# Latent attention with two head pairs scored together, rope products on four row groups, outputs taken out per item

## The diff under test

- `MLA_ITEMS` takes two pairs side by side: for each group of two pairs and each block, first one pair, then the other, so that items n and n + 1 (n even) have the same width.
- Scores are issued only at even n, for both items: four nope matmuls (two on each half of the rows) into banks 0 to 3, then four rope matmuls, one on each group of 32 rows. All four banks have to be emptied first.
- `QN` and `KN` have four buffers. Keys and queries of two pairs are made ahead of the loop; the second group's rope queries come at n = 1, their rotation at n = 3, keys at n = 1 and 5, queries at n = 3 and 5. They go through banks 4 and 5, which the turns use, instead of bank 7.
- Outputs of two items go into columns 0 to 255 of bank 6 or 7 in turn and are taken out by ACT and DVE at every odd n, eight times a layer instead of four.

```diff
-            S("mla_w_uq_2", (l,), 0, 3, [("c", 96 * h + 64, 32) for h in range(4 * g, 4 * g + 4)], (7,))
+            S("mla_w_uq_2", (l,), 0, 3, [("c", 96 * h + 64, 32) for h in range(4 * g, 4 * g + 4)], (4 if g else 7,))
...
-            S("mla_w_ukv_2", (l,), 0, 2, [("c", 128 * h, 64) for h in (2 * j, 2 * j + 1)], (7 if j else 5,))
-            S("mla_w_uq_2", (l,), 0, 3, [("c", 96 * h, 64) for h in (2 * j, 2 * j + 1)], (7,))
+            S("mla_w_ukv_2", (l,), 0, 2, [("c", 128 * h, 64) for h in (2 * j, 2 * j + 1)], ((5, 6, 5, 4)[j],))
+            S("mla_w_uq_2", (l,), 0, 3, [("c", 96 * h, 64) for h in (2 * j, 2 * j + 1)], ((7, 5, 5, 5)[j],))
...
-    MLA_ITEMS = [(j, i) for j in range(4) for i in range(4)]
+    MLA_ITEMS = [(2 * g + j, i) for g in range(2) for i in range(4) for j in range(2)]
+
+    def m_out_bank(n):
+        return 6 + n // 2 % 2
...
-                rotate(4 if g == 0 else 7, ("mq", l, g), PM, QR[g], ("mraw", l, g))
+                rotate(4, ("mq", l, g), PM, QR[g], ("mraw", l, g))
...
-                ps = [bank(2 * (n % 2) + b, ("am", l, n, b)) for b in range(2)]
-                q.wait_ge(("mqn", l, j), ("mkn", l, j), ("mq", l, j // 2), ("kr", l))
-                for b in range(2):
-                    r = slice(64 * b, 64 * b + 64)
-                    e.matmul(ps[b][:, 0:w], QN[j % 2][r, own], KN[j % 2][r, 0:w], start=True, stop=False, skip_group_check=True)
-                for b in range(2):
-                    r = slice(64 * (j % 2) + 32 * b, 64 * (j % 2) + 32 * b + 32)
+                ps = [bank(b, ("am", l, n + b // 2, b % 2)) for b in range(4)]
+                q.wait_ge(("mqn", l, j), ("mkn", l, j), ("mqn", l, j + 1), ("mkn", l, j + 1), ("mq", l, j // 2), ("kr", l))
+                for b in range(4):
+                    r = slice(64 * (b % 2), 64 * (b % 2) + 64)
+                    e.matmul(ps[b][:, 0:w], QN[j + b // 2][r, own], KN[j + b // 2][r, 0:w], start=True, stop=False,
+                             skip_group_check=True)
+                for b in range(4):
+                    r = slice(32 * b, 32 * b + 32)
                     m = e.matmul(ps[b][:, 0:w], QR[j // 2][r, own], KR[r, 0:w], start=False, stop=True, skip_group_check=True)
                 m.then_inc(q.did("as", l, n))
+                q.note("as", l, n + 1)
...
-                o = bank(6, ("aol", f"mla{l}", j)) if i == 0 else PS[6]
+                o = PS[m_out_bank(n)] if n % 2 else bank(m_out_bank(n), ("mlow", l, n + 1))
...
-                if n < 16:
+                if n < 16 and n % 2 == 0:
                     m_scores(n)
...
             def m_values(n):
-                j, i = MLA_ITEMS[n]
-                if i == 3:
+                if n % 2:
                     q.wait_ge(("av", l, n), *f2)
-                    e.activation(YS[0].hi[:, j, :], PS[6], ACT.Copy).then_inc(q.did("aoh", f"mla{l}", j))
+                    e.activation(m_both(YS[0].hi, n), m_outs(n), ACT.Copy).then_inc(q.did("mhigh", l, n))
```

More of the change, by code:

```diff
@@ L1488, in pe_program @@
             next(rope, None)
-            m_keys()
-            m_queries()
+            for _ in range(2):
+                m_keys()
+                m_queries()
             rope = m_rope(1)
             for n in range(16 + 3):
-                if n < 16:
+                if n < 16 and n % 2 == 0:
                     m_scores(n)
@@ L1500, in pe_program @@
                     m_values(n - 3)
-                j, i = divmod(n, 4)
-                if n in (0, 3):
+                if n in (1, 3):
                     next(rope, None)
-                if j < 3 and i == 1:
+                if n in (1, 5):
                     m_keys()
-                if j < 3 and i == 2:
+                if n in (3, 5):
                     m_queries()
@@ L2405, in m_rope @@
                 q.wait_ge(("mm", i), *f2)
-                e.activation(QR[g], PS[7], ACT.Copy, scale=96.0 ** -0.5).then_inc(q.did("ev", i, 0))
+                e.activation(QR[g], PS[plan[i][6][0]], ACT.Copy, scale=96.0 ** -0.5).then_inc(q.did("ev", i, 0))
                 q.note("mraw", l, g)
@@ L2410, in m_queries @@
                 i = chunk("mla_w_uq_2")
-                q.wait_ge(("mm", i), *(f2 if j < 2 else [("as", l, 4 * j - 5)]))
-                e.activation(QN[j % 2], PS[7], ACT.Copy, scale=96.0 ** -0.5).then_inc(q.did("ev", i, 0))
+                q.wait_ge(("mm", i), *f2)
+                e.activation(QN[j], PS[plan[i][6][0]], ACT.Copy, scale=96.0 ** -0.5).then_inc(q.did("ev", i, 0))
                 q.note("mqn", l, j)
@@ L2444, in sb_keys @@
                 q.wait_ge(("mm", i), *([("sbs", l, j - 2, 2)] if j > 1 else f if j else [("as", l, 15)]))
-                e.activation(KS[j % 2], PS[7], ACT.Copy).then_inc(q.did("ev", i, 0))
+                e.activation(KS[j % 2], PS[plan[i][6][0]], ACT.Copy).then_inc(q.did("ev", i, 0))
                 q.note("sbk", l, j)
@@ L2453, in act_program @@
                 q.note("vm", l, ti)
-            chunk("mla_w_ukv_2")
-            m_queries(0)
+            for j in range(2):
+                chunk("mla_w_ukv_2")
+                m_queries(j)
             for n in range(16 + 4):
@@ L2468, in act_program @@
                     sb_keys(0)
-                j, i = divmod(n, 4)
-                if n == 0:
+                if n == 1:
                     m_rope(1)
-                if j < 3 and i == 1:
+                if n in (1, 5):
                     chunk("mla_w_ukv_2")
-                if j < 3 and i == 2:
-                    m_queries(j + 1)
+                if n in (3, 5):
+                    m_queries((n + 1) // 2)
             q.note(f"end_mla{l}", "act")
@@ L3480, in m_values @@
             def m_values(n):
[L3481 to L3485, removed]
+                if n % 2:
+                    q.wait_ge(("mhigh", l, n))
+                    e.tensor_tensor(m_both(YS[0].lo, n), m_outs(n), m_both(YS[0].hi, n).bitcast(F32), ALU.subtract
+                                    ).then_inc(q.did("mlow", l, n))
+                    for j in (2 * (n // 8), 2 * (n // 8) + 1):
+                        q.note("aol", f"mla{l}", j)
             rope = m_rope(0)
@@ L3490, in dve_program @@
             next(rope, None)
-            m_keys(0)
-            chunk("mla_w_uq_2")
+            for j in range(2):
+                m_keys(j)
+                chunk("mla_w_uq_2")
             rope = m_rope(1)
@@ L3502, in dve_program @@
                     chunk("w_in_2")
[L3503 to L3509, removed]
                 if n == 1:
@@ L3513, in dve_program @@
                     b_rest(7)
+                if n in (1, 3):
+                    next(rope, None)
+                if n in (1, 5):
+                    m_keys((n + 1) // 2 + (n == 1))
+                if n in (3, 5):
+                    chunk("mla_w_uq_2")
             q.note(f"end_mla{l}", "dve")
```

26 lines of the change are left out of this document (16 added, 10 removed).

## What the kernel has to compute

```python
for l in range(DEPTH):
    h = rmsnorm(x, norm_mix_g[l])
    proj = h @ w_in[l]
...
    q = (rmsnorm(c_q, ...) @ mla_w_uq[l]).reshape(B, S, 8, 64 + 32)
    kv = (rmsnorm(c_kv, ...) @ mla_w_ukv[l]).reshape(B, S, 8, 64 + 64)
    k_rot = broadcast(apply_rope(k_pe), 8 heads)
    q_a = concat([q[..., :64], apply_rope(q[..., 64:])])
    k_a = concat([kv[..., :64], k_rot])
    y_a = causal_softmax_attention(q_a, k_a, kv[..., 64:], 96 ** -0.5)
    y_b = stick_breaking_attention(...)
    y_c = retention(...)
...
# causal_softmax_attention, for each block of 128 queries (4 of them):
    s = q[start:end] . k[:end] * scale, masked
    outs.append(softmax(s) . v[:end])
```

## The kernel as it stood

| what | value |
|---|---|
| median of 3 runs | 3651.04 us (3649.74 to 3657.98) |
| the profiled execution's own time | 3659.8 us |
| span of that execution | 3658.0 us |
| mean granted TensorE clock | 0.992 |
| busy: PE, DVE, ACT, POOL | 98%, 52%, 42%, 10% |

### Its profile

How to read it: one execution, slowest core, us unless ns; L and a number is a source line. 1 busy time by engine, 2 the same in 40 slices (tenths; PEclk the granted TensorE clock), 3 DMA queues, 4 the chain that set the end, 5 groups by cost and what they waited for, 6 DMA issues and landing times.

```text
span 3658.0 us, 45706 instructions
## 1 busy us (share of the span) xinstructions
PE 3576.7 (98%) x18504; PEld 3006.5 (82%) x18504; DVE 1909.7 (52%) x3069; ACT 1528.2 (42%) x2584; POOL 383.0 (10%) x305
## 2 busy tenths in 40 slices
PE   8999999999999999999999999999999999999999
PEld 6898889999989777888767778888886777888887
DVE  4738797666666365445655443433346544343333
ACT  4246544444452473333458332332335744234232
POOL 0000032222210000000100010110100001011011
PEclk8999999999999999999999999999999999999999
DMA  6510241222235232233211223332321122332222
GB/s 254 173 53 1 87 150 58 70 69 70 67 132 169 67 116 91 89 102 97 80 54 48 90 85 96 103 98 92 99 91 54 47 82 80 95 107 92 98 93 86
DMA packets 112531, 337.13 MB, mean 92 GB/s; under 512 B 11840, under 2 KB 29120, under 8 KB 111808
## 3 DMA queue, kind: packets, MB, share of 16 engines
q1 hardware_dynamic: 103824, 301.70, 25.7%
q10 hardware_dynamic: 8496, 32.51, 2.5%
HBM read 330.49 MB, written 2.10 MB: 91 GB/s over the span
## 4 chain that ended last, share of the span: by engine, by line
PE 83%; DVE 6%; ACT 3%; issue 1%; ACTq 0%; DVEq 0%
PE ps L808 53%; PE ps L1172 8%; PE ps L1224 5%; PE ps L861 4%; PE ps L844 2%; PE ps L1539 1%; PE ps L1336 1%; PE ps L1327 1%; PE ps L1348 1%; PE ps L1078 1%; PE ps L1580 1%; PE ps L1010 1%; PE ps L1553 1%; PE ps L1403 1%; PE ps L1051 0%
## 5 line engine op out<-in xcount | busy, mean ns | idle before, releaser
L2694 DVE TENSOR_TENSOR wlo<-raw,whi 128x1024 fp32r<-128x1024 f32 (+3 forms) x583 | 621.6, 1069 | 644.5 <-ACT whi L1695 644.3
L1695 ACT ACTIVATE whi<-raw 128x1024 fp32r<-128x1024 f32 (+3 forms) x583 | 524.4, 902 | 723.5 <-PE ps L808 435.9
L808 PE MATMUL ps<-bh,whi 128*128 128x512 f32 x1248 | 495.1, 397 | 0.1
L808 PE MATMUL ps<-bh,wlo 128*128 128x512 f32 x1248 | 486.2, 390 | 0.5 <-DVE wlo L2694 0.5
L808 PE MATMUL ps<-bl,whi 128*128 128x512 f32 x1248 | 486.1, 390 | 0.0
L808 PEld LDWEIGHTS ps<-bh,whi 128*128 128x128 f32 x1248 | 234.6, 188 | 58.3 <-issue 7.6
L808 PEld LDWEIGHTS ps<-bl,whi 128*128 128x128 f32 x1248 | 234.7, 188 | 50.1 <-issue 2.9
L808 PEld LDWEIGHTS ps<-bh,wlo 128*128 128x128 f32 x1248 | 234.4, 188 | 50.4 <-DVE wlo L2694 1.0
L808 PE MATMUL ps<-ah,whi 128*128 128x384 f32 (+1 forms) x768 | 252.5, 369 | 7.7 <-DVE mod L2754 5.2
L808 PE MATMUL ps<-ah,wlo 128*128 128x384 f32 (+1 forms) x768 | 248.3, 364 | 0.5 <-DVE wlo L2694 0.5
L808 PE MATMUL ps<-al,whi 128*128 128x384 f32 (+1 forms) x768 | 248.3, 364 | 0.0
(11 more groups left out here) (481 smaller groups left out, 7457.0 us busy)
## 6 DMA issues: line engine op xcount, KB each, us to landing
raw<-weights_d SPq DMA_DIRECT2D x431, 512.0 KB, 3.5
aw<-ada_d ACTq DMA_DIRECT2D x56, 512.0 KB, 4.0
aw<-ada_d SPq DMA_DIRECT2D x40, 512.0 KB, 8.2
raw<-weights_d SPq DMA_DIRECT2D x80, 256.0 KB, 2.6
raw<-weights_d SPq DMA_DIRECT2D x44, 192.0 KB, 2.3
x<-nab_d SPq DMA_DIRECT2D x24, 256.0 KB, 2.7
x<-x_t_d SPq DMA_DIRECT2D x4, 1024.0 KB, 5.7
dt<-rtab_d SPq DMA_DIRECT2D x16, 256.0 KB, 2.9
```

What stands on the lines that cost most here:

```text
L808: m = e.matmul(p[:, 0:n], tiles(w, i)[:, k, :], xs[:, x0 + k, c0:c0 + n], start=pi == 0 and k == 0 and ti == 0, stop=i == job and k == kt ...
L1695: e.activation(flat(WHI, key), src, ACT.Copy).then_inc(q.did("hi", key))
L2694: e.tensor_tensor(flat(WLO, key), src, flat(WHI, key).bitcast(F32), ALU.subtract).then_inc(q.did("lo", key))
```

## Measured

The kernel needs nearly the same time, 0.34% more.

The changed kernel takes 3665.65 us (median of 8 runs, 3663.38 to 3669.38) against 3653.93 us for the kernel before (8 runs, 3649.74 to 3659.31): a ratio of 1.0034, 95% interval 1.0025 to 1.0044. It is slower, by 11.7 us; forecast were 17.7, and the time lies in the range.

What follows compares the result with a forecast made beforehand. TensorE (PE), issuing matmuls or standing still, was taken to bound the kernel. Per layer 12.6 us of waits less 8.3 saved gave +8.6 in all; clock falls +9.1; 3651.0 plus 17.7 made 3669, range 3655 to 3682.

Steps and rivals of the forecast that it cites:

- the law: Attention loop: second turn waits for ACT's copies behind two exponentials, 1.90 to 2.82 us after the score block; sum 7.8.
- Score banks: Next scores at n=8, 12, 14 wait for DVE's odd-item reductions, queued behind yal: +2.4 us a layer.
- Shared banks: Rotation at n=3, keys and queries at n=5 wait for ACT to empty banks 4 and 5: +4.3 us a layer.
- Tail: Wait of 1.7 us at the stage's end grows by .4, as the last two items come together.
- Rival A: Waits come but the clock holds: 3660 us, down to 3646 where the two estimated waits are smaller; chance .18.
- Saving: PE saves 8.3 us a layer: nope blocks 1.6, rope blocks 5.9, fewer weight matmul blocks between attention blocks .8.
- rival C: Four rope products on four row groups run two by two, losing 4.3 us a layer of saving: 3677; chance .12.
- law of blocks: Price of a nope or rope block on PE, start to start: .2 us fixed and .215 per 128 columns.
- Net of the waits and the saving: Per layer of the latent attention, added waits of 12.6 us less 8.3 saved: +4.3, before the clock.
- The clock: PE's clock falls to its lower level after long standing: 4 falls a layer at 1.3 us each, +9.1 in all.
- The signs named ahead: Rope block 1.06 us, turn waits about 9.5 a layer, new waits some 13 together, several stretches of clock near .5.
- Rival B: DVE and ACT work ahead and shared banks are free in time, so only the saving counts: 3634 us; chance .08.

Runs made afterwards that it cites:

- a_copies: Changed kernel with ACT's copies of item n-2's transposed weights moved ahead of the exponentials of item n; 3649.2 us.
- a_best: Changed kernel with ACT's copies ahead of exponentials, DVE's odd-item scaling ahead of reductions and yal last, PE's two mixer projections ahead of two turns; 3633.2 us.
- b_copies: Kernel before with ACT's copies of item n-2 moved ahead of the exponentials of item n; 3647.9 us.
- best_rope2: a_best with the four rope products on two row groups, two by two, instead of four groups; 3642.1 us.
- a_fill: Changed kernel with idle matmuls put where PE stands, no wait of the program removed; 3660.4 us.
- b_both: b_copies with PE also issuing the first two stick-breaking mixer projections ahead of the turns of items 14 and 15; 3649.7 us.

## Afterwards

### Why the prediction was right, point by point

- **What bounds the stage; the law.** Right. 2.82 was given for 512 columns and 2.82 measured; by the law the turn waits in the loop were to be 7.8, they are 9.2 − 1.9 = 7.3. a_copies shows the cause: with the copies ahead of the exponentials no turn waits for them.
- **Score banks.** 2.4 given, 2.2 measured. **Shared banks.** 4.3 given, 2.2 + 1.8 = 4.0 measured. **Tail.** 1.7 + .4 given, 1.9 measured. These three stood on estimates between wide bounds, but the chains behind them were right too: behind the block's end the scores of item 12 start at 3.59 (3.4 to 3.6 given), the rotation at 4.95 (4.9), the keys at 5.44 (5.5). Rival A's lower part, in which they vanish, is out.
- **Saving.** 8.3 given; 7.9 by a_best against b_copies. The rope block came out at its best case, so rival C is out; best_rope2 gives 4.0 a layer for it, where 4.3 was given. The nope block of 512 columns takes 1.91 (1.92 by the law of blocks). The .8 for fewer weight blocks was not tried by itself. The Trainium skill's 3.07 for four-fold row packing ("TensorE: Matmul & The Clock Gate", Part 3) doesn't show here: by it the block of 512 columns would have been an estimated .26 longer than 1.06 (.86 × (4 / 3.07 − 1), the fixed .2 left out), and it is 1.07.
- **Net of the waits and the saving.** 4.3 a layer given. With the clock at 1.00 the stage of layer 0 is 85.05 (a_fill) against 81.56, so 3.5; waits less saving give 11.0 − 7.9 = 3.1, and the .4 between is not accounted for.
- **The clock: the term that was mis-sized.** I took 4 falls a layer at 1.3, +9.1 in all. The trace shows 2 a layer, and a_fill prices the four at 6.9. With the one of before off, at 1.4 by its layers (1.3 by the earlier trace rows), that is +5.5. I had assumed that half of the places with 1.4 us of standing or more would lead to a fall, and the doubled ones first; both doubled ones did so in layer 0, one in layer 1, and of the single ones only the one ahead of the last scores of layer 1. Why it is these and not others, no run shows.
- **Sum.** 2 × 3.5 + 5.5 = 12.5 in the stage and 11.7 in the medians, against 8.6 + 9.1 = 17.7. The sign and the mechanisms were right; the size was half again too large, by the stage 3.6 of it by the clock and 1.6 by waits and saving.
- **Luck in the time itself.** 3669 lies only 3.4 from 3665.65 because the kernel before came out at 3653.93 over eight runs, 2.9 above the 3651.04 of the three that the forecast was added to.
- **The signs named ahead.** The rope block, the new waits and the clock came as listed. "Some 13 together" and the turn's 9.5 do not follow from the prediction's own terms, which give 9.9 for the turn and 16.6 with the 2.4 and 4.3; measured are 9.2 and 15.4.
- **Rival B** (faster, since DVE and ACT can work ahead) failed as a forecast of this change, and the runs say why: the two engines had the time for it, but not the order. With ACT's, DVE's and PE's order moved, the changed kernel is 21.8 us faster than the kernel before beside it (3633.2 against 3654.97). 7.0 of that ACT's order alone gives without the pairing (b_copies); the other 14.7 are the pairing with the other two orders. Without the pairing PE's order gained nothing (b_both), and DVE's was not tried; there it could bring at most the 1.6 a layer that b_copies still waits for DVE's scaling.

### What to carry to other kernels

When the leading engine's work is made shorter and grouped, look at the order on the engines that empty its banks: a copy that releases a bank belongs ahead of work that is not waited for until the next round, and an instruction that waits for another engine belongs behind the reductions that free the banks. Price a new wait as a chain from the end of the block that starts it, with the durations of the trace, and take off what the leading engine has to do meanwhile. A change that loses time may only lack its matching order on the others, so move one order at a time before it is dropped, and make the same move in the kernel before, so that the order's gain isn't put down to the change.

### What the runs showed of the hardware

- Four fp32 products on four groups of 32 rows took the time of two on two groups (1.07 and 1.06 for 512 columns); two by two they took 1.92.
- PE's clock fell to 1.2 GHz (.50) after some stretches of standing and not after others of the same length. In the changed kernel the waits of 1.34 and .75 ahead of the last scores left it at 1.00 in layer 0; in layer 1 the same two were followed by .50 (2840 to 2842), and the block took 3.65 instead of 1.99:

```profile
1895.36 1.99 PE L1468 MATMUL ps<-kn,qn 64*128 64x512 f32 x8 [0.75 <-DVE tiny L3486]
...
2838.93 3.65 PE L1468 MATMUL ps<-kn,qn 64*128 64x512 f32 x8 [0.75 <-DVE tiny L3486]
```

- A fall cost 1.4 to 1.7 us, by layers of one run with the same waits. Idle matmuls in the waits kept the clock up, for a net gain of 5.3 us.
